# Merging the heads of an mLSTM layer: squares on ScalarE, one product per head on VectorE

## The edit

The sums of squares are made by ScalarE: one `Square` per head with an accumulated sum. In layer 0 tiles 2 and 3 are done inside the scan, the others behind it. The sigmoid of the gate moves ahead of the last scan output. VectorE multiplies each head of a tile by the reciprocal root and by the gate in one instruction; its squares, its sums and GpSimd's product go. The split of unit 2 moves from ahead of the merge to behind the root (ScalarE) and behind the product of tile 1 (VectorE).

```diff
@@ ScalarE
+                def sums_of_squares(tt, i):
+                    act.wait_ge(hacc_done, hacc_base + i + 1)
+                    for hd in range(HEADS):
+                        c = slice(hd * P, hd * P + P)
+                        last = nc.scalar.activation(diag[:, 0, c], hacc[:, tt, c], ACT.Square,
+                                                    accum_out=msq[:, 0, tt, hd:hd + 1])
+                    chain(last)
+
+                hacc_base = 8 * l
...
                     if l == 0 and i in (2, 4, 6):
                         o_tile(i // 2)
-                split_to(POS[f"out{l}", 2])
-                act.wait_ge(*t.read(f"o {l} {W // P - 1}"))
-                nc.scalar.activation(o[:, 0:W // P, :], o[:, 0:W // P, :], ACT.Sigmoid).then_inc(o_ready, 1)
-                act.wait_ge(*t.next(sumsq_ready, W // P))
+                    n_out = len(outputs[l])
+                    if l == 0 and i in (4, 5):
+                        sums_of_squares(i - 2, 3)
+                    if i == n_out - 2:
+                        act.wait_ge(*t.read(f"o {l} {W // P - 1}"))
+                        nc.scalar.activation(o[:, 0:W // P, :], o[:, 0:W // P, :], ACT.Sigmoid).then_inc(o_ready, 1)
+                split_to(POS[f"out{l}", 1])
+                sums_of_squares(1, n_out - 2)
+                sums_of_squares(0, n_out - 1)
                 nc.scalar.activation(msq[:, 1, 0:W // P, :], msq[:, 0, 0:W // P, :], ACT.Sqrt, bias=cols("eps"),
                                      scale=1.0 / HD).then_inc(root_ready, 1)
+                split_to(POS[f"out{l}", 2])
@@ VectorE
-                split_to(POS[f"out{l}", 2])
-                for tt in range(W // P):
-                    if tt >= 2:
-                        dve.wait_ge(*t.next(sumsq_ready))
-                    chain(TTn(t512[:, tt % 2, :], hacc[:, tt, :], hacc[:, tt, :], ALU.mult))
-                    nc.vector.tensor_reduce(msq[:, 0, tt, :], t512[:, tt % 2, :].rearrange("p (h s) -> p h s", h=HEADS),
-                                            AX.X, ALU.add).then_inc(sumsq_ready, 1)
-                dve.wait_ge(*t.next(sumsq_ready, 2))
+                split_to(POS[f"out{l}", 1])
                 dve.wait_ge(*t.next(root_ready))
+                dve.wait_ge(*t.next(o_ready))
                 chain(nc.vector.reciprocal(msq[:, 2, 0:W // P, :], msq[:, 1, 0:W // P, :]))
                 for tt in range(W // P):
-                    hv = hacc[:, tt, :].rearrange("p (h s) -> p h s", h=HEADS)
-                    TTn(hv, hv, wide(msq[:, 2, tt, :], P, [P, HEADS, P]), ALU.mult).then_inc(normed, 1)
+                    for hd in range(HEADS):
+                        c = slice(hd * P, hd * P + P)
+                        last = STT(hacc[:, tt, c], hacc[:, tt, c], msq[:, 2, tt, hd:hd + 1], o[:, tt, c],
+                                   ALU.mult, ALU.mult)
+                    last.then_inc(merged, 1)
+                    if tt == 1:
+                        split_to(POS[f"out{l}", 2])
@@ GpSimd
-                pool.wait_ge(*t.next(o_ready))
-                for tt in range(W // P):
-                    pool.wait_ge(*t.next(normed))
-                    TTp(hacc[:, tt, :], hacc[:, tt, :], o[:, tt, :], ALU.mult).then_inc(merged, 1)
```

More of the change, by code:

```diff
@@ L447, in backbone @@
         decay_ready, kw_ready = sem("decay_ready"), sem("kw_ready")
-        sumsq_ready, root_ready, normed, merged, y_hi_done = (sem("sumsq_ready"), sem("root_ready"), sem("normed"),
-                                                              sem("merged"), sem("y_hi_done"))
+        root_ready, merged, y_hi_done = sem("root_ready"), sem("merged"), sem("y_hi_done")
         gg_ready, pmax_done, hacc_done = sem("gg_ready"), sem("pmax_done"), sem("hacc_done")
```

## The computation

```python
def mlstm_merge(hh, g_norm, o):
    hn = hh * lax.rsqrt(jnp.mean(hh * hh, axis=-1, keepdims=True) + EPS)      # per head, 128 channels
    b, _, t, _ = hn.shape
    hn = hn.transpose(0, 2, 1, 3).reshape(b, t, MLSTM_DIM) * g_norm.astype(jnp.float32)
    return hn.astype(o.dtype) * o                                             # o = sigmoid(u @ w_o)
...
        h = h + g1 * (jnp.concatenate([y_conv, y_mlstm], axis=-1) @ w_out[layer])
```

## The kernel as it stood

| | |
|---|---|
| median of 3 runs | 1841.56 us (1841.44 to 1848.08) |
| profiled execution, its own time | 1845.08 us |
| span of the profiled execution | 1843.3 us |
| TensorE (PE) busy | 1732.8 us, 94% |
| weight loads (PEld) busy | 1423.9 us, 77% |
| VectorE (DVE) busy | 1341.0 us, 73% |
| ScalarE (ACT) busy | 966.8 us, 52% |
| GpSimd (POOL) busy | 24.0 us, 1% |
| mean granted clock of TensorE | 0.961 |

### Its profile

The page is one execution under the profiler, slowest core; times in us unless marked ns, Lnnn a source line. Parts: engine busy times, 40 slices in busy tenths (PEclk is TensorE's granted clock), DMA queues, the critical chain, the costliest instruction groups (busy, mean ns, idle before and its releaser), DMA issues.

```text
span 1843.3 us, 25734 instructions
## 1 busy us (share of the span) xinstructions
PE 1732.8 (94%) x8576; PEld 1423.9 (77%) x8576; DVE 1341.0 (73%) x1819; ACT 966.8 (52%) x1192; POOL 24.0 (1%) x26
## 2 busy tenths in 40 slices
PE   6689999889999998989977999999999999999997
PEld 3455888778888887887777877788878787888886
DVE  3556457657666663475474988989888998899897
ACT  4333234433212212243253777778778777778785
POOL 0000000100000000000100000000000000000000
PEclk8789999999999999989997999999999999999998
DMA  6345320217555552433221998999899998999994
GB/s 267 114 160 192 113 84 1 92 61 236 183 183 182 182 184 92 137 120 109 69 74 41 316 343 304 358 311 383 319 345 341 340 362 311 361 316 367 318 382 187
DMA packets 111230, 407.43 MB, mean 221 GB/s; under 512 B 12352, under 2 KB 12352, under 8 KB 111040
## 3 DMA queue, kind: packets, MB, share of 16 engines
q1 hardware_dynamic: 111168, 406.59, 62.9%
HBM read 405.49 MB, written 1.05 MB: 221 GB/s over the span
## 4 chain that ended last, share of the span: by engine, by line
PE 65%; DMA 13%; DVE 11%; ACT 5%; issue 5%; DVEq 1%; POOL 0%; ACTq 0%; SPq 0%; POOLq 0%
PE bank L1419 19%; PE bank L1421 18%; PE bank L1420 18%; DMA raw<-stream 13%; DVE wlo L893 6%; ACT whi L625 3%; PE bank L1820 2%; PE bank L1437 2%; PE bank L1464 1%; PE bank L1486 1%; DVE h L1347 1%; PE bank L1551 1%; PE bank L1685 1%; PE bank L1908 1%; ACT L625 0%
## 5 line engine op out<-in xcount | busy, mean ns | idle before, releaser
L625 ACT ACTIVATE whi<-raw 128x1024 fp32r<-128x1024 f32 x712 | 735.4, 1057 | 464.5 <-PE bank L1421 273.3
L893 DVE TENSOR_TENSOR wlo<-raw,whi 128x1024 fp32r<-128x1024 f32 x712 | 846.1, 1222 | 151.2 <-ACT whi L625 136.6
L1419 PE MATMUL bank<-whi,xe_hi 128*128 128x512 f32 (+1 forms) x768 | 294.3, 383 | 7.1 <-DVE wlo L893 7.0
L1421 PE MATMUL bank<-whi,xe_lo 128*128 128x512 f32 (+1 forms) x768 | 287.5, 374 | 0.0
L1420 PE MATMUL bank<-wlo,xe_hi 128*128 128x512 f32 (+1 forms) x768 | 286.7, 373 | 0.0
L1419 PE MATMUL bank<-u_hi,whi 128*128 128x512 f32 (+1 forms) x672 | 255.4, 380 | 32.9 <-DVE wlo L893 15.8
L1420 PE MATMUL bank<-u_lo,whi 128*128 128x512 f32 (+1 forms) x672 | 251.6, 374 | 0.0
L1421 PE MATMUL bank<-u_hi,wlo 128*128 128x512 f32 (+1 forms) x672 | 251.3, 374 | 0.0
L1419 PEld LDWEIGHTS bank<-whi,xe_hi 128*128 128x128 f32 x768 | 144.6, 188 | 42.9 <-DVE wlo L893 18.6
L1419 PEld LDWEIGHTS bank<-u_hi,whi 128*128 128x128 f32 x672 | 132.4, 197 | 57.4 <-DVE wlo L893 23.0
L1421 PEld LDWEIGHTS bank<-whi,xe_lo 128*128 128x128 f32 x768 | 144.4, 188 | 27.2
(11 more groups left out here) (230 smaller groups left out, 1949.4 us busy)
## 6 DMA issues: line engine op xcount, KB each, us to landing
raw<-stream SPq DMA_DIRECT2D x768, 512.0 KB, 5.8
h<-tokens SPq DMA_DIRECT2D x1, 2048.0 KB, 14.0
out<-result SPq DMA_DIRECT2D x2, 512.0 KB, 2.6
par<-params SPq DMA_DIRECT2D x1, 721.5 KB, 4.1
```

The source lines that it names most:

```text
L625: nc.scalar.activation(whi[n % SLOTS][:, c], raw[n % SLOTS][:, c], ACT.Copy).then_inc(hi_ready, 1)
L893: TTn(wlo[n % SLOTS][:, c], raw[n % SLOTS][:, c], whi[n % SLOTS][:, c].bitcast(f32), ALU.subtract).then_inc(lo_ready, 1)
L1419: mm(dst, a_hi, b_hi, start=start, stop=False)
L1421: return mm(dst, a_lo, b_hi, start=False, stop=stop)
```

## Timing with the edit

Change in run time: -0.32%.

| | before | changed |
|---|---|---|
| median of 20 runs | 1846.57 us (1839.0 to 1852.76) | 1840.86 us (1833.53 to 1846.72) |
| ratio | | 0.9968, 95% interval 0.9953 to 0.9983 |
| profiled execution, its own time / span | 1845.08 / 1843.3 us | 1836.7 / 1834.9 us |
| layer 0's stage | 43.30 us | 39.24 us |
| layer 1's stage | 28.48 us | 28.11 us |

The account below looks back on a forecast made before the run. TensorE was taken to bound the kernel (94% busy). Gains of 4.6, 0.6 and some 2.2 us, less losses of 1 and up to 1 us, made net 5.5: 1841.56 less 5.5 gives 1836.0 us, range 1830.5 to 1842.5.

Parts of the forecast that it names:

- The first tile is there at about 330, before TensorE asks: Layer 0's merge: the new chain has the first merged tile ready at about 330 us, ending TensorE's 4.63 us wait.
- last accumulation 1 us later than 322.8: Layer 0: the last accumulation ends about 1 us later, as the sigmoid with table load precedes ScalarE's last copies.
- The pause moves ahead of the third unit, and net I count 0 to 0.5 us: Layer 1's merge: TensorE's 3.52 us pause moves ahead of the third unit, split behind both products; net 0 to 0.5 us.
- Four squares, which I estimate at 1.5 to 2 us: Layer 0, behind the last accumulation: four squares take 1.5 to 2 us, estimated from 1.14 us for four products.
- the fear that squares delay the scan by 3 us: Strongest way to be not faster: slow squares delay the scan by 3 us and layer 1 by 3 us; time 1842.
- up to 1 us in the scan: Layer 0's scan: a loss of up to 1 us, set against the gains.
- 1 us for the second unit and the last tiles: Layer 0: a loss of 1 us for the second unit and the last tiles, set against the gains.
- Some 2.2 us of half clock: Layer 0, behind TensorE's pause: some 2.2 us of half clock gained.
- The predicted 5.5 us: Net gain forecast for the change, taken off 1841.56 us to give 1836.0 us.

## Review

### Why the prediction was right in size and direction, and which steps missed

**The main cause.** The kernel got 0.32% faster (0.17% to 0.47%, 5.9 us) because TensorE's wait of 4.63 us for the first merged tile in layer 0 is gone, with the shorter waits for later tiles. Between two marks in each trace, its stage (from ScalarE's first decay exponential for the last scan output to TensorE's first matmul of the next norm), layer 0's merge took 39.24 us instead of 43.30, a gain of 4.06, and layer 1's 28.11 instead of 28.48. These 4.4 us lie within the interval of the measured gain. The two profiled spans differ by 8.4 us, but 4.16 of them are there before the first changed instruction runs.

The 4.06 us of layer 0 add up as follows. Gained: the 4.63 us, 0.7 of smaller waits behind them and 2.5 of half clock behind the pause (the granted clock was 0.50 from 336.0 to 341.7 us before, and 1.00 from 331 to 338 in the changed kernel). Lost: 1.3, as TensorE starts the output projection 6.67 instead of 5.40 us into the stage (5.40 with the scan's clock at half; the kernel with only the VectorE product changed had it at full and started at 4.58), and 2.5, as the clock is at half (0.50 for 5.5 us) at that start.

**"The first tile is there at about 330, before TensorE asks": right.** It was ready at 324.6 us and asked for at 331.0. Counted from the start of the stage it was ready at 13.9 us. The terms of the prediction (last accumulation 1 us later than 322.8, squares 1.5 to 2, table load 1.28, root 0.31, reciprocal 0.25, product 1.14) add up to 328.3 to 328.8 us or 13.5 to 14.0, so together they were right, and the "about 330" was over a microsecond too late by its own terms. With single parts of the change in the kernel before, the wait was 2.12 us (squares on ScalarE), 3.35 us (one VectorE product, nothing on GpSimd) and 2.36 us (split of the third unit moved): they take 2.51, 1.28 and 2.27 us off, 6.06 together, of a wait of 4.63. Squares and product together suffice in layer 0: with the split put back on top of the change, no wait for the tile returned and the stage stayed at 39.25 us. That GpSimd's product was the cause, since the wait bore its name, is refuted by the 3.35 us that stay without it.

**"The pause moves ahead of the third unit, and net I count 0 to 0.5 us" in layer 1: right, 0.37.** TensorE waits 2.46 us for the third unit's low part, split behind both products. That wait is 1.06 us shorter than the 3.52 before, but the twelve matmuls behind it came at half clock and took 2.25 us instead of 1.4. With that split put ahead of the products again in layer 1, its stage fell from 28.11 to 24.23 us, and the kernel was at 0.9936 of before (0.9908 to 0.9964). So the change gives back in layer 1 nearly all that its other parts gained there (24.22 us with the split put back in both layers, against 28.48 before). The moved split alone made that stage 4.1 us longer (32.54 against 28.48), about 0.5 of it by a slower clock in that trace's scan.

**"Four squares, which I estimate at 1.5 to 2 us": right as a term, for another reason.** Four squares alone take 1.25 us: the eight of the two tiles behind the scan took 2.5 (318.97 to 321.47). But ScalarE does the other tile's four first, and these were not done when the last accumulation ended at 319.54, so the step from there to the end of the squares took 1.9 us. The two tiles within the scan cost it nothing, and the fear that squares delay the scan by 3 us did not come true. The decay exponentials of the scan's last steps on ScalarE, in the kernel before and then in the changed one, stand at the same distances, 6.80 and 5.53 us, with the squares between them or not:

```profile
302.50 1.28 ACT L729 ACTIVATE t<-t,gg 128x128 f32<-128x128 f32 x4 [3.57 <-DVE t L1082]
...
309.30 1.28 ACT L729 ACTIVATE t<-t,gg 128x128 f32<-128x128 f32 x4 [3.50 <-DVE t L1082]
...
314.83 1.28 ACT L729 ACTIVATE t<-t,gg 128x128 f32<-128x128 f32 x4 [1.70 <-DVE t L1082]
```

```profile
298.34 1.28 ACT L728 ACTIVATE t<-t,gg 128x128 f32<-128x128 f32 x4 [3.57 <-DVE t L1097]
...
305.14 1.28 ACT L728 ACTIVATE t<-t,gg 128x128 f32<-128x128 f32 x4 [2.18 <-DVE t L1097]
...
310.67 1.28 ACT L728 ACTIVATE t<-t,gg 128x128 f32<-128x128 f32 x4 [1.65 <-DVE t L1097]
```

**The early sigmoid as a delay of VectorE's sum alone, "up to 1 us in the scan": the step that failed.** VectorE's last sum did start 0.9 us later (7.73 instead of 6.81 us into the stage). But the copies of `inter` (the part of the scan output that comes from the carried state) that the sigmoid holds back also free banks 0 and 1, into which the output projection writes first, so TensorE waited 1.85 us for them in this trace and 1.11 in another of the same code in layer 0. With the sigmoid put back behind the scan the wait went, but waits of 1.45 and 0.38 us came behind the later root, and the stage was 37.35 us. The trace of the early sigmoid in which the clock fell at the same place, in the scan, has 36.59, so there the early sigmoid saved 0.8 us in all. The other loss that the prediction counts, 1 us for the second unit and the last tiles, did not occur: TensorE waited for neither. That it stood in the sum for a loss elsewhere is luck.

**"Some 2.2 us of half clock" gained: gained, and lost again in the profiled execution.** Behind the pause 2.5 us came back. But the clock fell at the start of the projection, behind waits of 1.30 and 1.85 us, for a dozen matmuls that began 0.43 us apart instead of 0.23. In a second kernel with the same instructions in layer 0 no matmul of the projection was slow, and the stage took 36.59 instead of 39.24 us. Windows of 310 to 360 us, the changed kernel and then that one (the number behind the engines is the granted clock):

```profile
310.00:360.00 50.00, 46.36 (x229) 38.81 (x230) 30.92 (x76) 27.42 (x62) 0.00 (x0) 0.93 0.26 85
```

```profile
310.00:360.00 50.00, 46.66 (x235) 39.65 (x236) 33.48 (x81) 28.16 (x64) 0.00 (x0) 0.97 0.26 85
```

The two differ already in the scan. In the second one, as in the trace of the kernel before, eight products behind a wait of 1.96 us took 1.90 us (1.98 before); in the changed kernel's, behind the same wait, they took 1.16. Of two traces with the same clock in the scan, the gain of layer 0 is therefore 6.7 us (43.30 to 36.59). With the full clock in the scan there is no trace of the kernel before; as its last scan product would start 0.8 us earlier (3.66 instead of 4.48 us into the stage, as in the kernel before with only the product moved to VectorE), I estimate a stage of 42.5 and a gain of 3.2 us. The predicted 5.5 us lies between, from terms that erred both ways. What sets the clock in the scan, and how often each kind occurs over many runs, stays open: five of the eight traces had it at half, and two of the other three, those with the early sigmoid, had the slow start of the projection.

**The level.** 1836.0 us were predicted and 1840.86 measured, within the range of 1830.5 to 1842.5. The difference is that of the starting point: the three runs of before gave 1841.56 us, twenty gave 1846.57.

### What to carry to other kernels

A wait names the last link of a chain; price every link from the rows, and stop shortening when the chain ends before its reader asks, as here two parts of three were enough. When work is moved behind something to shorten one chain, ask for each stage which engine reads the moved result and in what order: the same move was neutral in layer 0, where tiles are turned ahead of the third unit, and cost 3.9 us in layer 1, where they are not. And an instruction put ahead of a copy delays everything that the copy releases, the bank as well as the data. Before two stages are compared, look where the clock fell in each: here it moved stages of equal code by 2.65 us (39.24 and 36.59), as much as the parts of the change do.

### What the runs showed of the hardware that was not expected

- A VectorE instruction with two SBUF operands took about twice as long beside a GpSimd product of two SBUF operands. A half of a split, 128x1024, took 1.22 us alone and 2.28 beside it. Of the four norm products of 128x512 in layer 0 before, the first two took 0.69 us each and the last two, with GpSimd running throughout, 1.75. The Trainium skill, "SBUF — State Buffer", section "Who interferes with whom", says that a VectorE instruction with two SBUF inputs contends with a GpSimd instruction that reads SBUF, since its second input comes through a read interface that the two share. The traces agree.
- A table load of ScalarE cost its 1.28 us and nothing visible around it: the load at 312.96 us ended at 314.24 and the sigmoid began at 314.26. The Trainium skill, "ScalarE: Activation LUTs", section "What ACT_TABLE_LOAD costs", gives 1283 ns for the load, with which the trace agrees, and about 1380 ns more for a drain, which this trace does not show.
- An accumulated square costs ScalarE hardly more than a copy: the squares of a tile start 0.295 us apart and take 1.2 us for four, and four scaled copies of 128x129 take 1.14 us. The read of the accumulator that follows each (0.19 to 0.21 us) overlaps the next square.
- Equal code does not give equal spans. From the end of layer 1's stage to the end of the span, where no kernel differs, the traces took 881.7 us (before), 882.0 (changed), 895.3 (split put back in both) and 897.1 (product alone). A single time of such a kernel says nothing on a gain of 5 us; a stage between two marks repeats to 0.01 us when the clock does (39.24 and 39.25 in layer 0, 24.23 and 24.22 in layer 1).
